# The norm's row scale moved behind the feed-forward products, with the first weight blocks interleaved

### What does this kernel compute?

```python
def rms_norm(x, g):
    xf = x.astype(jnp.float32)
    y = xf * lax.rsqrt(jnp.mean(xf * xf, axis=-1, keepdims=True) + EPS)
    return (y * g.astype(jnp.float32)).astype(x.dtype)

def swiglu(h, w_in, w_out):
    gate, up = jnp.split(h @ w_in, 2, axis=-1)
    return (jax.nn.silu(gate) * up) @ w_out

# in each of the two layers
x = x + 0.5 * swiglu(rms_norm(x, ffa_norm[l]), ffa_w_in[l], ffa_w_out[l])
h = rms_norm(x, mix_norm[l])
...                                   # attention and delta-rule branches, w_out
x = x + 0.5 * swiglu(rms_norm(x, ffb_norm[l]), ffb_w_in[l], ffb_w_out[l])
```

### What does the change do?

- At the norms ahead of a feed-forward part VectorE multiplies x by the gain alone (lnorm_gained), and TensorE turns that. The transposes of the first tile stand ahead of the last product of the part before, those of the second tile's first half inside or behind it, and those of its second half behind the first half of the first weight block.
- The row's scale is made meanwhile, put on a diagonal (diag_dve), spread by a product with ones (rstd_pe) to a PSUM bank, copied, and multiplied into gate and up sums in ffn_dve (two more VectorE operations for each block).
- The order of TensorE's first two weight blocks is: first half of block 0, transposes, first half of block 1, second half of block 0, rstd_pe, second half of block 1.
- The fillers at these norms go, but for four products at the first norm of the second layer; those at the middle norm stay.
- Behind the expert loop, x stays in SBUF and no longer in PSUM while the gate part (ple) ends; the final scale of x (ple_final_dve) comes after the scale's diagonal.
- The last group of the expert loop is unrolled behind the loop on TensorE, and in its last turn the gather for a turn that doesn't come is left out.

```diff
+def lnorm_gained(k, dve, n, t, half):
+    at = columns_half(half)
+    if t + half == 0:
+        dve.wait_ge(*k.at("gain_loaded", 16 * (n + 1)))
+    k.nc.vector.tensor_tensor(k.h[:, t, at], k.x[:, t, at], k.s(GAIN, D)[:, at], ALU.mult).then_inc(k.sem("h_ready"), 1)
+
+def diag_dve(k, dve, n, scales):
+    for t in range(NT):
+        dve.wait_ge(*k.at("norm_rstd", 4 * n + t + 1))
+        last = k.nc.vector.tensor_scalar(k.s(RSTD_DIAG, NT, P)[:, t, :], k.c("ident"), scales[t], None, ALU.mult)
+    last.then_inc(k.sem("diag_ready"), 1)
+
+def rstd_pe(k, pe, n):
+    b, full = k.claim(pe, ("rstd", n))
+    pe.wait_ge(*k.at("diag_ready", n + 1))
+    for t in range(NT):
+        last = k.nc.tensor.matmul(b[:, t * P:(t + 1) * P], k.c("ones"), k.s(RSTD_DIAG, NT, P)[:, t, :], start=(t == 0), stop=(t == NT - 1))
+    last.then_inc(full, 1)
...
+def late_norm_act(k, act, n, x_ready, between):
+    def square(t, half):
...
     square(0, 0)
     square(0, 1)
...
+    lnorm_hi(k, act, n, 0, 0)
+    lnorm_hi(k, act, n, 0, 1)
     lnorm_hi(k, act, n, 1, 0)
+    between()
+    square(1, 0)
+    square(1, 1)
+    lnorm_hi(k, act, n, 1, 1)
+    lnorm_root(k, act, n, 0)
+    lnorm_root(k, act, n, 1)
+
+def late_norm_dve(k, dve, link, n, evacuate, x_written):
+    def gained(t, half):
+        evacuate(t, half)
+        x_written(t, half)
+        lnorm_gained(k, dve, n, t, half)
+
+    gained(0, 0)
+    gained(0, 1)
+    gained(1, 0)
+    lnorm_lo(k, dve, n, 0, 0)
+    lnorm_lo(k, dve, n, 1, 0)
+    gained(1, 1)
+    lnorm_lo(k, dve, n, 0, 1)
+    lnorm_lo(k, dve, n, 1, 1)
+    for t in range(NT):
+        lnorm_variance(k, dve, link, n, t)
+    diag_dve(k, dve, n // 2, [k.s(STATS, 8)[:, 2 * t:2 * t + 1] for t in range(NT)])
...
+def ffn_first_pe(k, pe, n):
+    def last_turned():
+        lnorm_pe(k, pe, 2 * n, 1, (1,))
+    def block(j, h, between=None):
+        if h == 0:
+            opened[j] = ffn_in_banks(k, pe, n, 0, j)
+        if j == 0:
+            hT_written(k, pe, 2 * n, (h,))
+        ffn_in_block_pe(k, n, *opened[j], h, between)
+    opened = {}
+    block(0, 0)
+    last_turned()
+    block(1, 0)
+    block(0, 1)
+    rstd_pe(k, pe, n)
+    block(1, 1)
...
 def ffn_dve(k, dve, link, n):
     V_ = k.nc.vector
-    silu = k.s(SILU_TMP, 2, S)
+    silu, rstd = k.s(SILU_TMP, 2, S), k.s(RSTD_ROWS, S)
+    b, free = k.filled(dve, ("rstd", n))
+    V_.tensor_copy(rstd, b[:, 0:S]).then_inc(free, 1)
+    k.evacuated(dve, ("rstd", n))
...
-            both_added(k, silu[:, j, :], gate).then_inc(k.sem("gate_sum"), 1)
-            dve.wait_ge(*k.at("gate_sum", at))
+            link(both_added(k, silu[:, j, :], gate))
+            V_.tensor_tensor(silu[:, j, :], silu[:, j, :], rstd, ALU.mult).then_inc(k.sem("gate_sum"), 1)
             b, up_free = k.filled(dve, ("up", n, u, j))
             both_added(k, gate[:, 0:S], b).then_inc(up_free, 1)
             k.evacuated(dve, ("up", n, u, j))
+            link(V_.tensor_tensor(gate[:, 0:S], gate[:, 0:S], rstd, ALU.mult))
...
-def wout_pe(k, pe):
+def wout_pe(k, pe, before_last, in_last):
...
         for c in range(4):
+            if h == 1 and t + v == 2 and c in (0, 3):
+                (before_last if c == 0 else in_last)()
...
+            def gather_next(half):
+                b, full = turn_claim(pe, ("gather", half), it)
+                if final:
+                    pe.sem_inc(full, 1)
+                else:
+                    gather_turn(b, half).then_inc(full, 1)
...
-        with pe.Fori(0, groups_n) as group:
+        with pe.Fori(0, last) as group:
+            for turn in range(GROUP):
+                turn_pe(group, turn, False)
+        for turn in range(GROUP):
+            turn_pe(last, turn, turn == GROUP - 1)
...
+        if t + v == 2 and c == 6:
+            with k.inside(0):
+                lnorm_pe(k, pe, 0, 1, (0,))
...
+    V_.tensor_tensor(x, b[:, :], x, ALU.add).then_inc(free, 1)
+    k.evacuated(dve, ("proj", v, t))
+    with k.inside(0):
+        V_.tensor_tensor(k.h[:, t, at], x, k.s(PLE_BOTH, D)[:, at], ALU.mult).then_inc(k.sem("h_ready"), 1)
+    V_.tensor_tensor(sg, x, k.s(PLE_GAINS, D)[:, at], ALU.mult).then_inc(k.sem("x_scaled"), 1)
...
+    for t in range(NT):
+        ple_variance_dve(k, dve, link, t)
+    with k.inside(0):
+        diag_dve(k, dve, 0, [ple_sums(k)[2][:, 2 * t + 1:2 * t + 2] for t in range(NT)])
+    for t in range(NT):
+        ple_final_dve(k, dve, link, t)
...
     if k.part == 1:
-        warm_pe(k, pe, ("norm", 0, 0, 0), 8)
-    lnorm_pe(k, pe, 0, 0)
-    if k.part == 0:
-        spare_pe(k, pe)
-    else:
-        warm_pe(k, pe, ("norm", 0, 1, 0), 3)
-    lnorm_pe(k, pe, 0, 1)
-    if k.part == 1:
+        lnorm_pe(k, pe, 0, 1, (0,))
         warm_pe(k, pe, ("gate", 0, 0, 0), 4)
     ffn_pe(k, pe, 0)
...
-    wout_pe(k, pe)
-    lnorm_pe(k, pe, 2, 0)
-    warm_pe(k, pe, ("norm", 2, 1, 0), 9)
-    lnorm_pe(k, pe, 2, 1)
-    warm_pe(k, pe, ("gate", 1, 0, 0), 3)
-    ffn_pe(k, pe, 1)
+    wout_pe(k, pe, lambda: lnorm_pe(k, pe, 2, 0), lambda: lnorm_pe(k, pe, 2, 1, (0,)))
+    ffn_pe(k, pe, 1, next_norm)
```

More of the change, by code:

```diff
@@ L683, in lnorm_square @@
     st, at = k.s(STATS, 8), columns_half(half)
-    k.nc.scalar.activation(k.h[:, t, at], k.x[:, t, at], ACT.Square, accum_out=st[:, 2 * t + half:2 * t + half + 1])\
+    junk = k.h[:, t, at] if n == 1 else k.s(JUNK + 512 * (2 * t + half), 512)
+    k.nc.scalar.activation(junk, k.x[:, t, at], ACT.Square, accum_out=st[:, 2 * t + half:2 * t + half + 1])\
         .then_inc(k.sem("ss_ready"), 1)
@@ L722, in lnorm_lo @@
     k.nc.vector.tensor_tensor(lo, part(b, 4, P), hi, ALU.subtract).then_inc(free, 1)
[L725 to L732, removed]
 def warm_pe(k, pe, key, count):
@@ L741, in warm_pe, with lnorm_pe @@
         k.nc.tensor.matmul(k.bank[b][:, :], act[:, 8, 0:P], act[:, 8:10, :], start=(j == 0), stop=(j == count - 1))
-def lnorm_pe(k, pe, n, t):
-    for half in range(2):
+def lnorm_pe(k, pe, n, t, halves=(0, 1)):
+    for half in halves:
         pe.wait_ge(*k.at("h_ready", 4 * n + 2 * t + half + 1))
@@ L754, with lnorm_act, lnorm_dve @@
 HI_ORDER = ((0, 0), (0, 1), (1, 0), (1, 1))
-def lo_order(n):
-    return HI_ORDER if n == 1 else ((0, 0), (1, 0), (0, 1), (1, 1))
-def lnorm_act(k, act, n, x_ready):
+def lnorm_act(k, act, x_ready):
     spare = k.s(STATS, 8)[:, 6:7]
     k.nc.scalar.activation(spare, k.c("ones")[:, 0:1], ACT.Sqrt)
+    def square(t, half):
+        x_ready(t, half)
+        lnorm_square(k, act, 1, t, half)
+    square(0, 0)
+    square(0, 1)
+    lnorm_root(k, act, 1, 0)
+    square(1, 0)
+    lnorm_hi(k, act, 1, 0, 0)
+    square(1, 1)
+    lnorm_hi(k, act, 1, 0, 1)
+    lnorm_root(k, act, 1, 1)
+    lnorm_hi(k, act, 1, 1, 0)
+    lnorm_hi(k, act, 1, 1, 1)
+def lnorm_dve(k, dve, link, evacuate):
+    evacuate(0, 0)
+    evacuate(0, 1)
+    evacuate(1, 0)
+    lnorm_variance(k, dve, link, 1, 0)
+    lnorm_h(k, dve, 1, 0, 0)
+    lnorm_h(k, dve, 1, 0, 1)
+    evacuate(1, 1)
+    lnorm_lo(k, dve, 1, 0, 0)
+    lnorm_variance(k, dve, link, 1, 1)
+    lnorm_h(k, dve, 1, 1, 0)
+    lnorm_h(k, dve, 1, 1, 1)
+    for t, half in HI_ORDER[1:]:
+        lnorm_lo(k, dve, 1, t, half)
+def late_norm_act(k, act, n, x_ready, between):
     def square(t, half):
@@ L823, in ffn_uses @@
             uses.add(("up", n, u, j), 2 * j + 1)
+    uses.add(("rstd", n), 4)
     for t in range(NT):
@@ L832, in mm2, with ffn_in_block_pe, ffn_in_banks, ffn_out_pe @@
     return nc.tensor.matmul(bank[:, 0:S], w[1], both[:, 0:S], start=False, stop=stop)
+def ffn_in_block_pe(k, n, banks, w, h, between=None):
+    for g, (b, full) in enumerate(banks):
+        for c in range(4 * h, 4 * h + 4):
+            last = mm2(k.nc, b, [v[:, c, g * P:(g + 1) * P] for v in w], k.hT_both[:, c, :], start=(c == 0), stop=(c == KC - 1))
+        if h == 1:
+            last.then_inc(full, 1)
+        if g == 0 and between is not None:
+            between()
+def ffn_in_banks(k, pe, n, u, j):
+    banks = [k.claim(pe, key) for key in (("gate", n, u, j), ("up", n, u, j))]
+    return banks, weights_pe(k, pe, (f"ffn{n}", "in", u, j), 2 * P)
+def ffn_first_pe(k, pe, n):
[14 more added lines that the diff above has]
+    block(1, 1)
 def ffn_in_pe(k, pe, n, u):
+    if u == 0:
+        ffn_first_pe(k, pe, n)
+        return
     for j in range(2):
-        banks = [k.claim(pe, key) for key in (("gate", n, u, j), ("up", n, u, j))]
-        w = weights_pe(k, pe, (f"ffn{n}", "in", u, j), 2 * P)
+        banks, w = ffn_in_banks(k, pe, n, u, j)
         for h in range(2):
[L840 to L849, removed]
+            ffn_in_block_pe(k, n, banks, w, h)
+def ffn_out_pe(k, pe, n, u, out, before_last):
     nc = k.nc
@@ L860, in ffn_out_pe @@
             for v in range(2):
+                if t + v == 2 and before_last is not None:
+                    before_last()
                 for i in range(2):
@@ L871, in ffn_out_pe, with ffn_pe @@
         last.then_inc(k.shared("half_used"), 1)
-def ffn_pe(k, pe, n):
```

(146 more changed lines are left out.)

9 lines of the change are left out of this document (2 added, 7 removed).

### What did one profiled run look like?

How to read it: one execution, slowest core, us unless ns; L and a number is a source line. 1 busy time by engine, 2 the same in 40 slices (tenths; PEclk the granted TensorE clock), 3 DMA queues, 4 the chain that set the end, 5 groups by cost and what they waited for, 6 DMA issues and landing times.

```text
span 2453.6 us, 34874 instructions
## 1 busy us (share of the span) xinstructions
PE 2419.6 (99%) x13863; PEld 1713.7 (70%) x13863; DVE 920.0 (37%) x1736; ACT 888.6 (36%) x1457; POOL 1013.1 (41%) x430
## 2 busy tenths in 40 slices
PE   8999999999999999999999999999999999999999
PEld 6744444444444444468889899888888898998887
DVE  5622222222222222262248764332432388653322
ACT  6411111101111110154457624544444477425443
POOL 0000000000000000048877436788788785546886
PEclk9999999999999999999999999999999999999999
DMA  8799999999999999935555224465555553334654
GB/s 291 291 427 429 429 430 429 430 430 429 430 429 431 429 430 429 413 102 197 189 164 180 95 96 145 161 203 190 166 198 189 166 184 112 121 100 150 202 186 144
DMA packets 96584, 653.07 MB, mean 266 GB/s; under 512 B 10864, under 2 KB 13336, under 8 KB 69848
## 3 DMA queue, kind: packets, MB, share of 16 engines
q1 hardware_dynamic: 96472, 651.51, 69.1%
HBM read 650.22 MB, written 1.25 MB: 266 GB/s over the span
## 4 chain that ended last, share of the span: by engine, by line
PE 88%; DMA 8%; DVE 2%; ACT 1%; issue 1%; POOL 0%; SPq 0%; DVEq 0%; ACTq 0%
PE bank L2256 22%; PE bank L831 13%; PE bank L631 10%; PE bank L633 10%; PE bank L632 10%; PE bank L832 7%; DMA ring<-in_expert_units 4%; PE bank L2243 4%; DMA scratch<-in_expert_units 4%; PE bank L1226 3%; PE bank L2264 2%; PE bank L2272 1%; PE bank L1104 1%; PE bank L1075 1%; PE bank L1182 0%
## 5 line engine op out<-in xcount | busy, mean ns | idle before, releaser
L618 POOL TENSOR_TENSOR w_lo<-raw,w_hi 128x1024 fp32r<-128x1024 f32 (+2 forms) x424 | 1009.2, 2408 | 1198.2 <-ACT w_hi L612 1198.2
L2256 PE MATMUL bank<-ring,scratch 128*64 128x512 f32 x2304 | 513.4, 596 | 8.6 <-DMA ring<-in_expert_units 8.6
L831 PE MATMUL bank<-hT_both,w_hi 128*128 128x512 f32 x1408 | 498.3, 398 | 1.7 <-DVE hT_both L722 1.7
L612 ACT CAST w_hi<-raw 128x1024 fp32r<-128x1024 f32 (+2 forms) x424 | 422.3, 1042 | 169.1 <-PE bank L633 155.5
L832 PE MATMUL bank<-hT_both,w_lo 128*128 128x256 f32 x1408 | 395.9, 281 | 0.0
L2256 PEld LDWEIGHTS bank<-ring,scratch 128*64 128x64 f32 x2304 | 160.0, 137 | 323.2 <-issue 318.3
L831 PEld LDWEIGHTS bank<-hT_both,w_hi 128*128 128x128 f32 x1408 | 265.1, 188 | 67.6 <-issue 3.4
L2489 DVE TENSOR_TENSOR scratch<-bank,scratch 128x512 f32<-128x512 f32 x64 | 44.3, 692 | 594.8 <-PE bank L2272 590.7
L832 PEld LDWEIGHTS bank<-hT_both,w_lo 128*128 128x128 f32 x1408 | 266.7, 189 | 0.6
L909 DVE TENSOR_REDUCE scratch<-bank 128x256 f32<-128x512 f32 x88 | 60.8, 691 | 358.4 <-PE bank L832 358.4
L2256 PE MATMUL bank<-scratch 128*64 128x512 f32 x768 | 172.1, 596 | 2.2 <-DMA scratch<-in_expert_units 2.1
(11 more groups left out here) (372 smaller groups left out, 3360.1 us busy)
## 6 DMA issues: line engine op xcount, KB each, us to landing
ring<-in_expert_units SPq DMA_DIRECT2D x144, 2048.0 KB, 25.0
raw<-in_layer_halves SPq DMA_DIRECT2D x408, 512.0 KB, 4.4
scratch<-in_expert_units SPq DMA_DIRECT2D x47, 2048.0 KB, 25.9
ring<-in_first_units SPq DMA_DIRECT2D x11, 1024.0 KB, 10.0
ring<-in_ple_units SPq DMA_DIRECT2D x2, 2048.0 KB, 18.6
raw<-in_layer_halves SPq DMA_DIRECT2D x8, 424.0 KB, 3.4
scratch<-in_norm_gains SPq DMA_DIRECT2D x6, 512.0 KB, 6.1
raw<-in_layer_halves SPq DMA_DIRECT2D x4, 384.0 KB, 3.6
```

The costliest lines, as they stand in the source:

```text
L612: k.nc.scalar.copy(k.w[0][i % SPLIT_SLOTS][:, at], k.raw[n % RAW_SLOTS][:, 0:at.stop - at.start]).then_inc(k.shared("weights_hi"), 1)
L618: k.nc.gpsimd.tensor_tensor(k.w[1][i % SPLIT_SLOTS][:, at], k.raw[n % RAW_SLOTS][:, 0:at.stop - at.start], k.w[0][i % SPLIT_SLOTS][:, at], ...
L831: nc.tensor.matmul(bank[:, :], w[0], both, start=start, stop=False)
L2256: last = nc.tensor.matmul(b[g * SL:(g + 1) * SL, :], lhsT[:, c, :], w[:, c, g, :], start=start and c == 0, stop=stop and c == 3)
```

### How long did it take before?

| | |
|---|---|
| median of 3 runs | 2454.72 us (2454.32 to 2455.74) |
| the profiled execution's own time | 2455.39 us |
| its span | 2453.6 us |
| TensorE (PE) busy | 2419.6 us, 99% of the span |
| VectorE (DVE) busy | 920.0 us, 37% |
| ScalarE (ACT) busy | 888.6 us, 36% |
| GpSimd (POOL) busy | 1013.1 us, 41% |
| chain that ended last | PE 88%, DMA 8%, DVE 2%, ACT 1%, issue 1% |
| mean granted clock of TensorE | 0.999 |

### What did the forecast say?

TensorE was taken to bound all four stretches, much of its work filler; -1.9, 0 to +1, +3 and -1.6 us summed to between -1 and +1, giving 2454.5 us, range 2447 to 2460.5.

### Faster or slower?

Change in run time: +0.54%.

| | before | after |
|---|---|---|
| median | 2455.74 us (2454.32 to 2456.95, 5 runs) | 2468.03 us (2467.64 to 2469.18, 5 runs) |
| span of the profiled execution | 2453.6 us | 2466.8 us |
| TensorE busy | 2419.6 us | 2414.0 us |
| VectorE busy | 920.0 us | 1121.0 us |
| mean of one GpSimd split (L618) | 2408 ns | 2453 ns |

The kernel is slower by 12.3 us; the ratio is 1.0054, 95% interval 1.0043 to 1.0065. TensorE does 5.6 us less work and VectorE 201 us more.

The account below looks back on a forecast made before the run.

Parts of the forecast that it names:

- The sum: Whole kernel: -1.9, 0 to +1, +3 and -1.6 us, together between -1 and +1 us, no change that counts.
- The term of the opening: Norm opening the second layer: +3 us in the sum, the third block 2 to 4 us later, partly from a lowered clock.
- that of the second norms: Both second feed-forward norms: -1.6 us in the sum, the third block 0.8 us earlier at each.
- way to faster: VectorE gets through the rotary tables sooner and 8, 3 and 3 us hold: 2444 us; faster by over 0.2%: 0.31.
- The fillers on TensorE hide a wait that gain-only transposes shorten: First feed-forward product near 1067 for 1075.3 behind experts, 1763.3 for 1766.6 at second layer's opening, some 3 us sooner at second norms.
- The third block waits for VectorE: It needs the first block's banks: behind experts about unmoved with some 8 us idle, 2 to 4 us later at second layer's opening.
- At the second norms the third block 0.8 us earlier each: At each of the two second feed-forward norms: third block 0.8 us earlier, about 1.5 us of new wait remaining.
- The two multiplications and the copy at about 1.3 us: VectorE, behind the first gate and up sums: the scale's copy and two multiplications add about 1.3 us.
- The left-out gather brings 1.9 us: The left-out gather, 16 matmuls of 1.95 us dense on TensorE, comes off whole: -1.9 us.
- The way to slower: Third-block waits, with a lowered clock behind them, cost 1 to 2 us more each: 2460 us; slower by over 0.2%: 0.22.

### Why the prediction missed

The forecast was no change that counts, 2454.5 us in a range of 2447 to 2460.5; the kernel took 2468.03 us, slower by 12.3 us.

The main cause of the outcome: operations of VectorE with two SBUF inputs run beside GpSimd's weight split, and each is held for up to one split of 2.4 us. The change adds one such operation to every block (the gate sum's multiplication by the scale), and at the three norms inside the layers seven of the twelve gain multiplications now meet GpSimd, where in the kernel before all multiplications of the norms with two SBUF inputs ran with GpSimd idle. With the gate sum's and the gain multiplications reading PSUM, and all else as changed, the kernel took 2458.72 us, 9.3 us less. The second cause is that the scale comes late for the first block. With the scale left out of that form as well (and the gate sum made by a single operation again), it took 2451.41 us, 7.3 us less again; the waits of TensorE for VectorE at the third block fell from 13.0 to 7.0 us. The other parts of the change together bring 3.3 us against the kernel before.

These three figures are steps from one kernel to the next, so they add up by construction (-3.3 + 7.3 + 9.3 = 13.3 us; the kernel before stood at 2454.4 to 2455.7 us in the three comparisons, and the measured loss is 12.3). Taken in another order the shares are others: the scale left out of the changed kernel alone gave back 12.8 us, the gain multiplication from PSUM after that 3.8, since leaving the scale out also removes the gate sum's multiplication.

Part of the loss passes through TensorE's clock. In the profiled execution of the change three stretches behind waits (1766.4 to 1769.6, 1786.9 to 1790.1, 2278.4 to 2281.6) were granted 0.50 of full speed, that is 1.2 GHz, which the kernel before has nowhere between 1080 and 2450. Matmul pairs stood 0.64 us apart there for 0.35 at full speed. Five such pairs in a stretch make some 1.5 us, an estimate from these rows, so 3 to 4.5 us for the three. With both multiplications reading PSUM none of the three was there, and the 9.3 us include that. In the kernel with the scale left out, executions with a mean granted clock of 0.996 to 0.997 took 2456.5 to 2458.6 us and those with 0.998 or 0.999 took 2451.7 to 2453.9.

Point by point:

- *The sum.* It forecast -1.9 us for the gather, 0 to +1 behind the experts, +3 at the second layer's opening and -1.6 at the two second norms. The second norms are those ahead of each layer's second feed-forward part. Measured at the start of the last block's sum in each feed-forward part, the stretch with the experts cost 1.3 us (the gather in it), the opening 6.2 and the second norms 2.3 and 3.4. The term of the opening misses by 3 us and that of the second norms by 7, and the two make most of the error. As written the forecast's terms add up to -0.5 to +0.5 us, and with 2 to 4 us for the opening to -1.5 to +1.5. Its way to faster doesn't add up: 8, 3 and 3 us taken off 2454.7 leave 2440.7, not 2444.
- *The fillers on TensorE hide a wait that gain-only transposes shorten.* Right behind the experts (first product at 1066.5, forecast near 1067, before 1075.3) and at the second norms (2.6 and 3.1 us sooner, forecast some 3) this held. At the opening of the second layer it failed. The forecast had the first product some 3 us sooner. Before it came at 1767.3 (the forecast read about 1766.6), after at 1770.3 in a kernel that was already 3.5 us late, so 0.5 us sooner. Three gain multiplications, 0.69 us each with GpSimd idle, took 1.89 to 2.16 us. They met GpSimd because the gate sum's multiplication holds up each block's result, and with it the high part of the next weights and GpSimd's split. GpSimd ended at 1767.1, before at 1760.5. With both multiplications reading PSUM the first product came at 1764.0, in an execution that stood there within 0.2 us of the kernel before, so 3 us sooner as forecast.
- *The third block waits for VectorE.* The mechanism was right, and behind the experts the size too: some 8 us of new idle forecast, 7.87 measured, and the third block 0.7 us later than before. At the second layer's opening 2 to 4 us later was forecast and 5.7 measured; the first block's scale multiplication took 2.39 us there, for 0.42 behind the experts.
- *At the second norms the third block 0.8 us earlier each.* This is the step that failed in sign: it came 3.1 and 4.2 us later. The 1.5 us of wait at the third block were there (1.29 and 1.32 us). What the forecast hadn't counted is that the first half of the second block now stands 2.8 us after the first product, not 5.6, so its low part of the weights came 1.65 us too late. In the second layer TensorE then ran at half the clock (0.50 from 2278.4 to 2281.6); in the first the clock stayed full behind the same wait. And the last gain multiplication took 2.76 us. Finishing the first block before the second removed the wait for the weights and brought one for the norm's output in its place; that kernel took 2466.68 us, with executions from 2461.8 to 2470.2, so it doesn't say what the order is worth.
- *The two multiplications and the copy at about 1.3 us.* Mis-sized: the gate sum's alone took 1.81 us in the mean, and up to 2.64. In the steady blocks that cost TensorE nothing directly; it waited for the result at the third block alone, four times.
- *The left-out gather brings 1.9 us.* Not settled. The last scatter's start moved by 0.3 us, from 1028.94 to 1028.65. In the last turn TensorE waits 1.1 us for VectorE, which it didn't before: the work taken out had hidden part of VectorE's time. But in the six other kernels that were run, which share this loop, the same scatter began between 1026.2 and 1028.3, that is 0.6 to 2.7 us sooner than before, and of the kernel before there is one profile.
- The way to slower named in the forecast was the low clock behind the waits, with 2460 us. It is part of the outcome; the port conflict was not among its rivals.

### What carries over to other kernels?

Before moving a multiplication on VectorE, look at where its two inputs lie and what GpSimd does at that time: 0.42 us beside an idle GpSimd became 1.8 us beside a busy one, and a product of the same size with one input in PSUM stayed at 0.43. A scale taken behind the products leaves the path to the first product but joins the path that frees the first banks, so follow the first block through to the block that reuses its banks. Where fillers cover a wait, the gain is bounded by the next resource, here weights that another engine prepares just in time.

### What did the runs show of the hardware?

The conflict is mutual, and it reaches a small operation and one with a single SBUF tensor input too. In the kernel after, the final scaling of x (one SBUF tensor input, 128 x 1024, L2789) took 2.94 us beside GpSimd (its twin, begun at 1075.2 while GpSimd was idle, took 0.8 us, 1.3 columns per ns for the 0.74 of the gain multiplication, so at a faster rate than that one), and a 128 x 1 multiplication (L3158) 2.18 us, where the same one took 0.15 us at 1776.6 with GpSimd idle.

```profile
1076.03 2.94 DVE L2789 TENSOR_SCALAR x_res<-scratch 128x1024 f32<-128x1024 f32 x1
...
1079.00 2.18 DVE L3158 TENSOR_TENSOR scratch<-lvec 128x1 f32<-128x1 f32 x1
```

```profile
1776.63 0.15 DVE L3158 TENSOR_TENSOR scratch<-lvec 128x1 f32<-128x1 f32 x1
```

The Trainium skill, "SBUF — State Buffer", section "Who interferes with whom", has this as a lock held for the whole instruction, the later one blocking fully. The longest multiplication of the gate sum by the scale, 2.64 us, fits it: 0.42 us of its own and 2.2 of a split that takes 2.4. The split itself grew from 2408 to 2453 ns in the mean, and with both multiplications reading PSUM it was back at 2415.

The final scaling and the small multiplication stand ahead of the first gate sum behind the experts, so part of the 7.87 us wait at the third block there is a port conflict as well: some 4 us by the rows above (2.94 for 0.8, 2.18 for 0.15), an estimate. In the kernel before the final scaling read PSUM; its last two operations took 1.40 us together, and the small multiplication was held there too (1.39 us). No run takes this conflict away.

What stays open: no kernel was run that keeps the scale ahead of the norm's output with only the interleaving, that has the other block order together with the PSUM forms, or that moves the rotary tables off VectorE's path. How often the clock falls behind the waits is read from one profile of each kernel. And where the scale is left out, other values run through TensorE too, which no run tells apart from the time of the scale.
